# A hybrid decoder layer on eight cores: when the staged x loads are issued, and how the last down projection is parted

**Profiler page.** The page is one execution under the profiler, slowest core; times in us unless marked ns, Lnnn a source line. Parts: engine busy times, 40 slices in busy tenths (PEclk is TensorE's granted clock), DMA queues, the critical chain, the costliest instruction groups (busy, mean ns, idle before and its releaser), DMA issues.

```text
span 3014.5 us, 47451 instructions; the slowest of 8 cores (3008.7 to 3014.5 us)
## 1 busy us (share of the span) xinstructions
PE 2977.1 (99%) x17118; PEld 1677.0 (56%) x17118; DVE 2396.2 (79%) x2483; ACT 790.0 (26%) x1029; POOL 323.0 (11%) x610
## 2 busy tenths in 40 slices
PE   8999999999999999999999999999999999999997
PEld 5755567675444444444444444445664454557775
DVE  4579995799999638999987437999998269999543
ACT  3221233412113314112123214112224141124412
POOL 1101011011001000000001000001111000011111
PEclk8999999999999999999999999999999999999999
DMA  9995499989547567547646567455975564549874
GB/s 182 160 181 99 75 168 160 191 127 205 92 63 137 88 138 150 81 75 155 144 80 131 90 124 153 74 81 102 200 140 101 92 129 67 100 75 174 160 121 86
DMA packets 111540, 373.15 MB, mean 124 GB/s; under 512 B 11856, under 2 KB 14032, under 8 KB 111312
## 3 DMA queue, kind: packets, MB, share of 16 engines
q0 software_dynamic: 86400, 277.91, 57.7%
q1 hardware_dynamic: 24768, 92.02, 9.6%
q10 hardware_dynamic: 144, 0.17, 0.0%
HBM read 614.37 MB, written 33.55 MB: 215 GB/s over the span
## 4 chain that ended last, share of the span: by engine, by line
PE 96%; DMA 2%; DVE 1%; issue 0%; ACT 0%; DVEq 0%; SPq 0%; ACTq 0%; POOLq 0%
PE ps L1008 96%; DMA region<-xT 1%; PE ps L961 1%; DMA wslot<-wpack 0%; DMA hT<-xT 0%; DVE hT L1309 0%; DVE hT L1288 0%; DVEq L798 0%; ACT fs L1049 0%; DVE rs L1317 0%; DVE acc L1462 0%; DVE region L1456 0%; PE ps L971 0%; ACT fs L1098 0%; SPq L1522 0%
## 5 line engine op out<-in xcount | busy, mean ns | idle before, releaser
L1008 PE MATMUL ps<-uT,wslot 128*128 128x480 bf16 (+2 forms) x11136 | 1965.4, 338 | 12.2 <-DMA wslot<-wpack 5.0
L1008 PEld LDWEIGHTS ps<-uT,wslot 128*128 128x128 bf16 x11136 | 1091.8, 98 | 869.1 <-issue 15.5
L1363 DVE SCALAR_TENSOR_TENSOR acc<-abuf,vecs_sb,acc 128x960 f32<-128x960 f32 (+2 forms) x1200 | 1218.5, 1062 | 14.4 <-ACT acc L1157 2.7
L1008 PE MATMUL ps<-region,wslot 128*128 128x480 bf16 (+2 forms) x4104 | 723.7, 338 | 0.0
L1483 POOL DMA_DIRECT2D wslot<-wpack x600 | 316.9, 528 | 2657.4 <-PE ps L1008 2621.4
L1008 PEld LDWEIGHTS ps<-region,wslot 128*128 128x128 bf16 x4104 | 401.6, 98 | 312.9
L1028 ACT ACTIVATE ff<-ps 128x960 f32<-128x960 f32 (+2 forms) x197 | 171.5, 871 | 862.7 <-PE ps L1008 862.4
L1246 DVE TENSOR_TENSOR region<-ff,ps 128x960 bf16<-128x960 f32 (+2 forms) x219 | 218.5, 998 | 90.4 <-PE ps L1008 85.2
L1008 PE MATMUL ps<-acc,wslot 128*128 128x480 bf16 (+2 forms) x1632 | 276.9, 328 | 0.7 <-DVE acc L1462 0.4
L1008 PEld LDWEIGHTS ps<-acc,wslot 128*128 128x128 bf16 x1632 | 159.2, 98 | 111.6 <-issue 2.6
L1317 DVE TENSOR_TENSOR rs<-rs,fs 128x960 f32<-128x960 f32 (+2 forms) x125 | 126.6, 1013 | 37.9 <-ACT fs L1098 37.6
(11 more groups left out here) (87 smaller groups left out, 941.8 us busy)
## 6 DMA issues: line engine op xcount, KB each, us to landing
wslot<-wpack POOLq DMA_DIRECT2D x400, 512.0 KB, 6.3
wslot<-wpack POOLq DMA_DIRECT2D x160, 352.0 KB, 5.0
region<-xT SPq DMA_DIRECT2D x32, 480.0 KB, 10.5
hT<-xT SPq DMA_DIRECT2D x12, 960.0 KB, 22.1
h<-hT SPq DMA_DIRECT2D x12, 960.0 KB, 9.7
hT<-h SPq DMA_DIRECT2D x12, 960.0 KB, 6.4
outT<-hT SPq DMA_DIRECT2D x12, 960.0 KB, 11.6
wslot<-wpack POOLq DMA_DIRECT2D x40, 256.0 KB, 5.6
```

The source lines that it names most:

```text
L1008: last = pe.matmul(ps[:, h * BANK:h * BANK + n], lhsT=lhs, rhs=rhs[:, h * n:(h + 1) * n], start=(k == 0), stop=(k == nk - 1))
L1363: dve.scalar_tensor_tensor(out=a, in0=ab_at(m, j, k, TL[m]), scalar=vcol(V_ADW + j * CA + k), in1=a, op0=ALU.mult, op1=ALU.add).then_inc(m ...
```

**Timings so far.**

| what | us |
|---|---|
| median of 3 runs | 3180.0 |
| lowest and highest run | 3035.58, 3283.12 |
| the profiled execution, its own time | 3016.03 |
| its span, slowest core (6) | 3014.5 |
| spans of the 8 cores | 3008.7 to 3014.5 |
| PE busy | 2977.1 (99%) |
| DVE busy | 2396.2 (79%) |
| ACT busy | 790.0 (26%) |
| mean DMA rate of the core | 124 GB/s |

**Task.**

```python
D_MODEL, BATCH, SEQ, D_FF, CA, CB = 1024, 8, 4096, 2816, 31, 3

def swiglu(x, w_gate, w_up, w_down):
    return (jax.nn.silu(x @ w_gate) * (x @ w_up)) @ w_down

h = x
h = h + 0.5 * swiglu(rmsnorm(h, ffn1_norm), ffn1_w_gate, ffn1_w_up, ffn1_w_down)
z = rmsnorm(h, mix_norm) @ w_in
a_val, a_gate, b_B, b_C, b_x, g_a, g_b = jnp.split(z, SPLITS, axis=-1)
a = causal_depthwise_conv(a_val * jax.nn.sigmoid(a_gate), a_dw_w) + a_dw_b   # 31 taps
y_a = jax.nn.silu(layernorm(a, a_ln_g, a_ln_b)) @ a_w_out
y_b = (b_B * causal_depthwise_conv(b_C * b_x, b_conv_w)) @ b_w_out           # 3 taps
h = h + (jax.nn.sigmoid(g_a) * y_a + jax.nn.sigmoid(g_b) * y_b) @ w_o
h = h + 0.5 * swiglu(rmsnorm(h, ffn2_norm), ffn2_w_gate, ffn2_w_up, ffn2_w_down)
return rmsnorm(h, final_norm)
```

**Change tried.** Staged x: pass 0 of the `xs` loads waits for the last residual add of the output projection (`hw`, t-2, chunk 7) and no longer for the last gated product ahead of that projection (`mm`). In the scheduler an `xs` load keeps the queue of SyncE for 4.8 us, where it was 0.6 us, and the pass 0 load lasts 8.0 us, where it was 4.0 us.

Last down projection: all 8 output chunks of its second half are computed in two parts, first 400 tokens of every chunk and then 240 tokens of every chunk, each group with a PSUM slot of its own. In the first part the last two squares go to the matmul with ones directly, in the second all eight. Every chunk is scaled by its gain on ScalarE (`yg`); the multiplication by the norm is one VectorE instruction for 4 chunks, and a store takes 4 chunks, where VectorE and GpSimd did one chunk at a time and a store took 2.

```diff
@@ -71,9 +71,9 @@
 DIRECT = {("x", 0): 1}
 DIRECT.update({("W", _t): 2 for _t in range(NT)})
 
-HALVED = (4, 5, 6, 7)
-
-GAINED = (2, 3, 4)
+ENDS = [(0, 400), (400, 240)]
+
+END_DIRECT = (2, KC)
 
 
 
@@ -204,7 +204,7 @@
             self.table = self.TABLE[ev[0]]
             dur += self.LOAD
         self.end[ev] = start + dur + self.LAT[eng]
-        self.clock[eng] = start + (0.6 if eng == "sp" else dur)
+        self.clock[eng] = start + (4.8 if ev[0] == "xs" else 0.6 if eng == "sp" else dur)
         self.seq[eng].append(ev)
         for n in self.next_of.get(ev, ()):
             self.left[n] -= 1
@@ -478,7 +478,7 @@
             else:
                 o.main += [[("gate", q, f), ("up", q, f)] for f in range(hf * FH, (hf + 1) * FH)]
             for d in range(KC):
-                if q == LQ and hf and d in HALVED:
+                if q == LQ and hf:
                     continue
                 o.add("pe", ("down", q, hf, d), pe_ns(22, t), [("act", q, hf * FH + FH - 1)] if d == 0 else [])
                 have = None
@@ -512,37 +512,34 @@
 
     def last_part():
         q, t = LQ, LT
-        first = HALVED[0]
-        for k in range(first):
-            o.add("act", ("sq", "Y", t, k), act_us(t), [("res", q, 1, k)] + (rs_freed_by(("Y", t)) if k == 0 else []),
-                  ring="fs" if k else None, until=("sum", "Y", t, k))
-            if k:
-                o.add("dve", ("sum", "Y", t, k), dve_us(t), [("sq", "Y", t, k), ("sq", "Y", t, 0) if k == 1 else ("sum", "Y", t, k - 1)], 2)
         o.add("act", ("yld", 0), 1.5, [("silu", q, FC - 1)])
-        for h in range(2):
-            for d in HALVED:
-                o.add("pe", ("dh", d, h), pe_ns(11, t))
+        for h, (_, n) in enumerate(ENDS):
+            ns = KC - END_DIRECT[h]
+            us = n / 960.0
+            for d in range(KC):
+                o.add("pe", ("dh", d, h), 11e-3 * (n / 2.4 + 2.5), [("act", q, FC - 1)] if d == 0 and h == 0 else [])
+                if d == 0 and h == 0:
+                    o.pace["dh", 0, 0] = {("act", q, FC - 1): 9e-3 * (n / 2.4 + 2.5)}
                 o.main.append([("dh", d, h)])
-                o.add("dve", ("rh", d, h), dve_us(t) / 2, [("dh", d, h)])
-                own = d == KC - 1
-                o.add("act", ("yq", d, h), act_us(t) / 2, [("rh", d, h), ("yld", 0)], ring="fs",
-                      until=("yst", h) if own else ("ys", d, h))
-                if not own:
-                    o.add("dve", ("ys", d, h), dve_us(t) / 2, [("yq", d, h), ("sum", "Y", t, d - 1) if d == first else ("ys", d - 1, h)], 1)
-            o.add("act", ("yhi", h), act_us(t) / 2, [("ys", KC - 2, h)], ring="fs", until=("yst", h))
-            o.add("dve", ("ylo", h), dve_us(t) / 2, [("yhi", h)], 1)
-            o.add("pe", ("yst", h), pe_ns(3, t), [("ylo", h), ("yq", KC - 1, h)])
+                o.add("dve", ("rh", d, h), 0.1 + us, [("dh", d, h)])
+                free = rs_freed_by(("Y", t)) if d == 0 and ns else []
+                o.add("act", ("yq", d, h), 0.1 + 0.8 * us, [("rh", d, h), ("yld", 0)] + free,
+                      ring="fs" if d >= ns > 0 or d and ns or d == ns else None, until=("yst", h) if d >= ns else ("ys", d, h))
+                if d and d < ns:
+                    o.add("dve", ("ys", d, h), 0.1 + us, [("yq", d, h), ("yq", 0, h) if d == 1 else ("ys", d - 1, h)], 1)
+                o.add("act", ("yg", d, h), 0.1 + 0.8 * us, [("yq", d, h)], 1)
+            if ns:
+                o.add("act", ("yhi", h), 0.1 + 0.8 * us, [("ys", ns - 1, h)], ring="fs", until=("yst", h))
+                o.add("dve", ("ylo", h), 0.1 + us, [("yhi", h)], 1)
+            o.add("pe", ("yst", h), 1e-3 * ((2 if ns else 0) + KC - ns) * (n / 2.4 + 2.5),
+                  ([("ylo", h)] if ns else []) + [("yq", d, h) for d in range(ns, KC)])
+            o.pace["yst", h] = {("yq", KC - 1, h): 0.9e-3 * (KC - 1 - ns) * (n / 2.4 + 2.5)}
             o.stats.append([("yst", h)])
-            o.add("act", ("yln", h), act_us(t) / 2, [("yst", h)])
-            o.add("act", ("yex", h), act_us(t) / 2, [("yln", h)])
-            for k in range(KC):
-                if k in GAINED:
-                    o.add("act", ("yg", k, h), act_us(t) / 2, [("yq", k, h) if k in HALVED else ("sq", "Y", t, k)], 1)
-                    o.add("pool", ("yp", k, h), 0.75, [("yg", k, h), ("yex", h)])
-                else:
-                    o.add("dve", ("yf", k, h), dve_us(t) / 2, [("yex", h)], 3)
-            for c in range(4):
-                o.add("sp", ("yo", c, h), 3.3, [("yp" if k in GAINED else "yf", k, h) for k in (2 * c, 2 * c + 1)])
+            o.add("act", ("yln", h), 0.1 + 0.8 * us, [("yst", h)] + (rs_freed_by(("Y", t)) if h else []))
+            o.add("act", ("yex", h), 0.1 + 0.8 * us, [("yln", h)])
+            for c in range(2):
+                o.add("dve", ("yf", c, h), 0.1 + 4 * us, [("yex", h)] + [("yg", k, h) for k in range(4 * c, 4 * c + 4)], 3)
+                o.add("sp", ("yo", c, h), 3.3, [("yf", c, h)])
 
     def x_norm(t, q):
         prev = ("up", q, FC - 1)
@@ -554,10 +551,10 @@
             for p in range(2):
                 need = [stage_freed_by(t, p, k)]
                 if p == 0:
-                    need += [("mm", t - 2, KC - 1), ("bh1", t - 2, KC - 1)]
+                    need += [("hw", t - 2, KC - 1), ("bh1", t - 2, KC - 1)]
                 if p == 1:
                     need.append(("ln", "x", t))
-                o.add("sp", ("xs", t, p, k), 4.0, need)
+                o.add("sp", ("xs", t, p, k), 8.0 if p == 0 else 4.0, need)
         if t > 1:
             norm("x", t, lambda k: ("xs", t, 0, k), 4, [("uf", q, KC - 1)])
         for k in range(KC):
...
@@ -911,9 +904,20 @@
                 return b_act(k, UNITS[q][0])
             return uT[0][:, k, 0:n] if q == 0 else acc_lo(k, UNITS[q][0])[:, 0:n]
 
-        def half(ap, h):
-            n = TL[LT] // 2
-            return ap[:, h * n:(h + 1) * n]
+        def end_part(ap, h):
+            a, n = ENDS[h]
+            return ap[:, a:a + n]
+
+        def end_square(k, h):
+
+            n = ENDS[h][1]
+            if END_DIRECT[h] == KC:
+                return fs[o.slot["yq", 0, h]][:].bitcast(BF16)[:, k * n:(k + 1) * n]
+            if k >= KC - END_DIRECT[h]:
+                return fs[o.slot["yq", k, h]][:].bitcast(BF16)[:, 0:n]
+            if k == 0:
+                return end_part(rs[RS_OF["Y", LT]], h)
+            return fs[o.slot["yq", k, h]][:, 0:n]
 
         def pair(d, t, c):
             a = KC * TOFF[t] + 2 * c * TL[t]
@@ -938,16 +942,21 @@
                 kind, t = ev[0], tile_of(ev)
                 n, ps, g = TL[t] // 2, in_slot(ev), group[ev]
                 if g >= 4 and takes_slot(ev):
-                    pe.wait_ge(*done(*psum_freed_by(freed_last(slot_seq[g - 4]))))
+                    pe.wait_ge(*done(*psum_freed_by(slot_seq[g - 4])))
                 if kind == "yst":
                     h = ev[1]
-                    pe.wait_ge(*done("ylo", h))
-                    pe.wait_ge(*done("yhi", h))
-                    pe.wait_ge(*done("yq", KC - 1, h))
-                    hi, lo, own = fs_hi(("yhi", h), n), fs_lo(("yhi", h), n), fs_hi(("yq", KC - 1, h), n)
-                    pe.matmul(ps[:, 0:n], lhsT=ones[:], rhs=hi, start=True, stop=False)
-                    pe.matmul(ps[:, 0:n], lhsT=ones[:], rhs=lo, start=False, stop=False)
-                    pe.matmul(ps[:, 0:n], lhsT=ones[:], rhs=own, start=False, stop=True).then_inc(s_step["yst"], 1)
+                    n = ENDS[h][1]
+                    parts = []
+                    if END_DIRECT[h] < KC:
+                        pe.wait_ge(*done("ylo", h))
+                        pe.wait_ge(*done("yhi", h))
+                        parts = [fs_hi(("yhi", h), n), fs_lo(("yhi", h), n)]
+                    for part in parts:
+                        pe.matmul(ps[:, 0:n], lhsT=ones[:], rhs=part, start=(part is parts[0]), stop=False)
+                    for k in range(KC - END_DIRECT[h], KC):
+                        pe.wait_ge(*done("yq", k, h))
+                        last = pe.matmul(ps[:, 0:n], lhsT=ones[:], rhs=end_square(k, h), start=(k == 0), stop=(k == KC - 1))
+                    last.then_inc(s_step["yst"], 1)
                     continue
                 if kind == "st":
                     pe.wait_ge(*done("lo", *ev[1:]))
@@ -966,10 +975,12 @@
                 pe.wait_ge(s_w[nl % NW], 16 * (nl // NW + 1))
                 w, b0 = wslot[nl % NW], slab_key(ev)[1]
                 if kind == "dh":
-                    h = ev[2]
+                    _, d, h = ev
                     for k in range(FH):
-                        last = pe.matmul(ps[:, h * BANK:h * BANK + n], lhsT=w[:, k * 128:(k + 1) * 128],
-                                         rhs=half(a_f(k, t), h), start=(k == 0), stop=(k == FH - 1))
+                        if d == 0 and h == 0:
+                            pe.wait_ge(*done("act", LQ, FH + k))
```

(88 more changed lines are left out.)

**Effect.** Run time went down by 0.53%.

The kernel after took 3020.1 us (median of 6 runs, 3018.07 to 3022.89). In its own runs beside it the kernel before had a median of 3231.56 us. The two undisturbed runs of the kernel before took 3035.58 and 3037.67 us. Undisturbed against undisturbed the ratio is 0.9947, with a 95% interval of 0.9927 to 0.9967: the kernel after is faster by about half a per cent. The clock was full on neither side of this ratio.

What follows compares the result with a forecast made beforehand. TensorE was taken to bound the kernel, busy for 2977.1 of 3014.5 us. 3014.5 - 7 - 5 gave about 3002 us, 0.4% less, which on the median of 3180 us is 3167 us; range 3000 to 3205.

Steps and rivals of the forecast that it cites:

- The 3002 us that the forecast named in passing: Whole kernel: 3014.5 - 7 - 5, about 3002 us for an execution like the profiled one, 0.4% less.
- The forecast's 7 us for this place: Output projection of tile 0: x loads begun behind the reload of h and squares placed later take 7 us off.
- all 6.3 us of idle time: Tile 0's output projection: TensorE busy for 12.85 of 15 us, then 15.81 of 20 us, while ScalarE's squares wait.
- The first reason given for it: Tile 0's output projection: x loads begun behind the reload of h leave it the DMA rate; part of the 7 us.
- 3 us for the lower clock within the stall: Tile 0's output projection: a clock of 0.89 and 0.91 costs about 3 us more on 28.7 us of busy time.
- The end: Tail of 16.1 us behind the last down matmul: second multiplication ends 5 to 6 us earlier; 5 us taken off.
- what the larger stores give back: End of the kernel: the larger last stores give back up to 1 us of the 5 to 6 us.
- The strongest way to the other side: Tile 0's second feed-forward layer: x loads meet the weight stream; 15 us of new stalls, about 3195 us; slower by over 2%: 0.04.

**Why the prediction was wrong, and where it was right.**

**The level was wrong: a saving was carried to a median that was not the kernel's own time.** The forecast took about 12 us off the profiled span of 3014.5 us, and then carried that, as 0.4%, to the median of 3180 us: 3167 us. The kernel after took 3020.1 us. The three times of before (3035.58, 3180.0, 3283.12 us) were not a spread around the kernel's own time. Their cores are not on record, but every later run of this kernel above 3080 us whose cores are had some of them at a mean granted clock of 0.971 or less. The profiled execution, 3016.03 us, already said so. Of the 160 us between the medians 3180.0 and 3020.1 us, only 13 to 14 are the change's: at an even clock the kernel before took 3014.78 to 3017.42 us on one chip, and the kernel after, beside it, 3001.32 to 3004.33 us. The 3002 us that the forecast named in passing was a span, 12 us below the one before; the spans of the kernel after at an even clock were 2996.3 to 3002.7 us, 13.7 us less on the median core of the profiled execution.

**The main cause of that gain, with the shorter end, is the place of five instructions in ScalarE's queue.** The squares of the next staged x stood in one block ahead of the evictions of the gate in tile 0's second feed-forward layer. Their loads were late on a full DMA, ScalarE waited, the evictions behind them came late, and TensorE waited for the first of them: 3.9 us on the median core, up to 6.1. The new kernel's scheduler sets one square behind an eviction, and this wait is gone on all 24 cores of three kernels with that order; with the old order it is there on 30 of the 32 cores profiled. With the staging edits alone the kernel took 3005.0 us on the median core, where it took 3013.7: 8.7 us. Of these 5.3 are idle time between 510 and 570 us (6.6 to 1.3 on the median core). The 3.4 that are left go, by an estimate from the rows of the slowest core, mostly with the clock, which was 0.89 to 0.91 there for 28.7 us of busy time and 1.00 now, about 3 us. The forecast's 7 us for this place were a little small.

The forecast put all 6.3 us of idle time on the slowest core down to the squares. 2.15 us of it were another wait: the norm's matmul stood for the reload of h. That wait fell from 1.4 to 3.0 us to between 0 and 1.4 us in the kernel after, but it was as short (0.6 to 1.6 us) with the old order and the early loads, when only the end was changed; so the fall is not shown to be the change's doing.

No run moved these squares alone. The new order shifts many places in the queues of ScalarE, VectorE and TensorE; what ties the gain to the squares is that the wait for the eviction comes and goes with their block ahead of it.

**The first reason given for it was not right.** The forecast said that the loads, begun behind the reload of h, would leave it the DMA rate, and named the place of the squares only second. With the loads issued as early as before and the new order kept, the spans were 2996.5 to 3000.4 us, those of the change. With the loads issued late and the old order kept, TensorE waited up to 11.8 us for the first eviction, and the kernel took 3014.73 to 3017.13 us, no less than before in spite of the shorter end (ratio 0.9997). So the wait of the loads on the chip is worth nothing, and the order is worth all of it. What makes the order is the scheduler's longer durations together with the later dependency in its model: with the durations alone it would still put three squares in a block ahead of the first eviction, an order that was not run.

**A term was missing: the clock behind the stall.** The forecast counted 3 us for the lower clock within the stall. On one of the chips the old order cost far more. With only the end changed, the granted clock was 0.81 from about 568 to 728 us, just behind 5.5 us of waiting, and 1.00 later on: 30 us. Spans and clocks of the same size stood in 21 of 40 pairs of cores of the kernel before and 18 of 36 with the end alone, on that chip; in none of 20 with the staging edits alone, in none of 4 with the early loads and the new order, and in none of 4 with the late loads and the old order. As the slowest core makes the time, 9 of 10 runs of the kernel before had it, and the staging edits alone measured 0.990 there. On another chip no such pair stood in the 40 of the kernel before, the 16 of the kernel after or the 32 with the late loads and the old order, and the whole change measured 0.9955. What stays open is the trigger: both kernels with such pairs had the stall and the early loads, and the kernel with the stall but late loads ran only once on the chip that shows it. The trace of the lower clock is of the kernel with the end alone; that it is the same place in the kernel before is inferred from equal spans and clocks.

The Trainium skill, "TensorE: Matmul & The Clock Gate", Part 1, tells of a peak-current limiter that takes a whole die to 13/16 of the clock (81.2%) once three of its cores run dense matmuls, and holds it while the load lasts. The level of 0.81 agrees with this trace. The extent differs: in the profiled execution of the kernel before, eight cores ran dense matmuls at a mean granted clock of 0.994 to 0.997, and with the end alone all eight were back at 1.00 after some 160 us, under the same load. In a run of the kernel after on the other chip, of 3299.2 us, the level held two cores of each die for some 1,700 us and then the other two for some 1,550 us, on these with no idle time of TensorE ahead of it. The measurement decides.

**The clock was full on neither side of the first comparison.** In its six runs one die of the kernel after stood at 0.990 to 0.994 and took 3011 to 3021 us, while the other took 2996 to 3001 us. In a later set of runs all eight cores of the same kernel were at 0.995 or more. That is the difference between 3020.1 us and 3003 us. But the two runs of the kernel before in that comparison, 3035.58 and 3037.67 us, lay some 20 us above its profiled execution as well. So the ratio of 0.9947 sets two lowered clocks against each other, and it agrees with the 0.9955 of even clocks in part by luck.

**The end was right, and a little small.** 5 us were forecast for the two parts of 400 and 240 tokens; the time behind the last down matmul fell from 16.1 to 9.7 us, 6.4 us. The steps were the forecast ones: no sums ahead of the last statistics, and the last two wide multiplications together in 2.2 us, where five took 4.3. The multiplications ended 5.4 us behind the last down matmul, where it was 11.3: 5.9 us earlier, for which 5 to 6 were forecast. The term that was mis-sized is what the larger stores give back, up to 1 us: each of them did land later (3.9 us, where it was 2.5), but the time from the last multiplication to the end of the span did not grow (4.3 us, where it was 4.8). On one chip, at an even clock, the median core took 3013.3 us before, 3005.2 with the staging edits alone, 3006.5 with the end alone and 2999.1 with both, in a run with the loads issued early: the two parts, 8.1 and 6.8 us, nearly add up to the 14.2 us of both.

**The strongest way to the other side did not come.** It had the late x loads collide with the weight stream of tile 0's second feed-forward layer, at 15 us. In the kernel after the DMA share is 1.03 from 545 to 565 us and TensorE is busy for 20.00 of 20 us; from 565 to 2970 us it is idle for about 1 us on every core.

**What to carry to other kernels.**

Where a simulated schedule fixes the order of in-order queues, look at what stands ahead of the PSUM evictions and waits for a DMA: one optimistic load time in the model can be a stall on the chip, and a more cautious model can be worth more than moving the load. Before a forecast is tied to a measured median, look at whether the profiled execution and the span of every core say the same; where they don't, forecast from the profiled execution. Test both halves of an edit that changes a dependency and a cost at once, as one of them may do nothing; and where the dependency also stands in the scheduler's model, test that apart from the wait on the chip.

**What the runs showed of the hardware that was not expected.**

TensorE's granted clock can stay at 0.81 for some 160 us behind a stall of 5.5 us, on pairs of cores and not by die, and then return to 1.00 while TensorE stays 100% busy: 30 us for a stall of under 6. Spans of this kind came on one chip in about half of the pairs (21 of 40), and on another in none of 40, with the same kernel. The same level also came without a stall: in one run of 3299.2 us cores 2, 3, 6 and 7 were at 0.81 up to about 1,730 us, and cores 0, 1, 4 and 5 from some 20 us before that to the end, with TensorE busy without a break as it came. One whole die can also stand at 0.990 to 0.994 in each of six runs; in the profiled one, stretches of 15 to 20 us averaged 0.96 and 0.94.
